# DeltaNet input stage on eight cores: key and value weights loaded as one piece ahead of the constants, another instruction order, and extra products on TensorE in planned gaps

## The edit

1. The k and v columns of each 128 rows of w_in are loaded by one DMA (1024 columns, rows of 2 KB in SBUF) where there were two of 512 columns, for the DeltaNet weights and, later, for those of the attention. TensorE's first product with keys or values waits for both. The first weight DMA is issued after the second block of x and not after the third.
2. SyncE waits for the key and value weights before it issues the constants, and with them all the later blocks of x.
3. Plan gets other durations, hold, SHIFT and SPREAD, so that the order of the DeltaNet stage is another one on every engine.
4. Where the plan sees TensorE idle for over 399 ns before a step that takes a PSUM bank, TensorE does extra products (identity by the identity repeated four times, 512 columns, written to the bank that the step then overwrites): 0.919 of the planned gap divided by 216 ns, at most 24. They stand behind the wait for the bank and ahead of the wait for the data.

```diff
--- before.py
+++ after.py
@@ -125,8 +125,9 @@
 
 
 
-    def __init__(self, pools, hold):
+    def __init__(self, pools, hold, fill_from=500.0, fill_part=0.0):
         self.steps = {}
+        self.fill_from, self.fill_part = fill_from, fill_part
         self.hold = hold
         self.pools = {p: [[0.0, ()] for _ in range(n)] for p, n in pools.items()}
 
@@ -134,7 +135,7 @@
         self.steps[key] = (engine, ns, rank, after, banks, table, late)
 
     def run(self):
-        self.order, self.engine, self.bank, self.freed, self.end = {}, {}, {}, {}, {}
+        self.order, self.engine, self.bank, self.freed, self.end, self.fill = {}, {}, {}, {}, {}, {}
         steps = self.steps
         left, follow = {}, {}
         for key, (engine, ns, rank, after, banks, table, late) in steps.items():
@@ -173,12 +174,16 @@
             if table is not None:
                 tab = table
             self.bank[key], self.freed[key] = [], []
+            free = clock[e]
             for p, held in banks:
                 pool = self.pools[p]
-                i = min((max([b[0]] + [self.end.get(k, 1e12) for k in b[1]]), i) for i, b in enumerate(pool))[1]
+                since, i = min((max([b[0]] + [self.end.get(k, 1e12) for k in b[1]]), i) for i, b in enumerate(pool))
+                free = max(free, since)
                 self.bank[key].append(i)
                 self.freed[key].extend(pool[i][1])
                 pool[i] = [t, tuple(held)]
+            if e == "pe" and banks and t - free > self.fill_from:
+                self.fill[key] = min(24, int(self.fill_part * (t - free) / 216.0))
             clock[e] = t + ns
             self.end[key] = t + ns + late
             self.order[e].append(key)
@@ -515,7 +520,7 @@
 
         return 4 * (tt - 2) + 3
 
-    plan = Plan({"proj": 2, "core": 6}, 746.282155)
+    plan = Plan({"proj": 2, "core": 6}, 481.180073, 399.143178, 0.918735)
     step = plan.step
     at = 0.5
     step(("hxl",), "sp", 100, at, [("xn", 3)], late=4500)
@@ -539,12 +544,12 @@
     step(("hln",), "act", 230, at + 0.2, [("hnm",)], table="exp")
     step(("hrx",), "act", 230, at + 0.2, [("hln",)], table="exp")
     step(("hmu",), "pool", 300, at + 0.2, [("hrx",)])
-    for w, late in (("g", 12000), ("k", 21500), ("v", 30000), ("q", 39000), ("z", 47000)):
+    for w, late in (("g", 12000), ("kv", 24000), ("q", 36000), ("z", 44000)):
         step(("wdn", w), "sp", 1, -20, late=late)
     for b in range(NB):
         tt = b // 4
         at = b - 6.5
-        step(("xl", b), "sp", 100, at, [("xn", x_before(b))] if b >= 5 else [], late=4500 if b > 4 else (6000, 10000, 12000, 14000, 24000)[b])
+        step(("xl", b), "sp", 100, at, [("xn", x_before(b))] if b >= 5 else [], late=4500 if b > 7 else (6000, 11000, 13500, 17000, 30500, 23000, 18500, 19000)[b])
         step(("sq", b), "act", 1060, at, [("xl", b), ("xT", b - 2), ("xn", b - 4)])
         step(("xln", b), "act", 210, at, [("sq", b)], table="exp")
         step(("xrs", b), "act", 210, at, [("xln", b)], table="exp")
@@ -570,7 +575,7 @@
         chains = tile_chains(tt)
         for i, cc in enumerate(chains):
             at = 4 * tt - 4.7 + 3.0 * i / len(chains)
-            ahead = ([("pj", tt, chains[i - 1])] if i else [("gb", tt)]) + [("wdn", "qkvz"[cc // 4])]
+            ahead = ([("pj", tt, chains[i - 1])] if i else [("gb", tt)]) + [("wdn", ("q", "kv", "kv", "z")[cc // 4])]
             if cc in ZC:
                 rz_free = [("rz", end_of_tile(tt))] if tt >= 3 else []
                 step(("pj", tt, cc), "pe", 2100, at, [("xnT", 4 * tt + 3)] + ahead + rz_free, banks=[("proj", [("zs", tt, cc)])])
@@ -696,27 +701,27 @@
 ...
     }
 
     def kind_of(key):
 
         return key[0] + str(key[2]) if key[0] in ("q", "ma", "mb", "ra", "rb", "le", "re") else key[0]
 
-    SHIFT = {"E1": 3.5273050, "E2": 0.5981657, "L0": 0.2632847, "M0": -3.5788553, ...}
-    SPREAD = {0: (-6.0236770, 7.2615438), 1: (-2.2963582, 3.1269642)}
+    SHIFT = {"E1": 2.6449620, "E2": -0.1654484, "L0": -0.4249564, "M0": -1.0119974, ...}
+    SPREAD = {0: (-3.9746814, 3.4781479), 1: (-3.1928402, 3.6164282)}
     CHAIN = ("pj", "hi", "st", "ho", "t0", "t1", "t2", "t3", "si", "vT", "vt", "sk", "zs")
 
     def rank_of(key, rank):
@@ -733,7 +738,7 @@
         plan.steps[key] = (engine, ns, rank_of(key, rank), after, held, table, late)
     plan.run()
     on = {e: tally("dn_" + e, plan.order[e]) for e in ("pe", "act", "dve", "pool")}
-    wdn_in = {w: sem("wdn_in_" + w) for w in "gkvqz"}
+    wdn_in = {w: sem("wdn_in_" + w) for w in ("g", "kv", "q", "z")}
     wdn_first = {}
     for tt in TTS:
         for cc in tile_chains(tt):
@@ -795,7 +800,7 @@
             if n >= 8 and (n - 8) % 4 == 0:
                 turn((n - 8) // 4)
 
-    wdf_in = {w: sem("wdf_in_" + w) for w in ("k", "v", "q")}
+    wdf_in = {w: sem("wdf_in_" + w) for w in ("kv", "q")}
     pos_in = sem("pos_in")
     rope_out = sem("rope_out")
     tab_in = [sem("tab_in%d" % i) for i in range(2)]
@@ -1108,6 +1113,10 @@
     def pe_bank_free(*key):
         for k in plan.freed[key]:
             P.wait_ge(*done(*k))
+        if plan.fill.get(key) and key != ("xT", 0):
+            bank = {"proj": proj_ps, "core": core_ps}[plan.steps[key][4][0][0]][plan.bank[key][0]]
+            for _ in range(plan.fill[key]):
+                P.matmul(bank[:, :].rearrange("p (h t) -> p h t", h=4), lhsT=identb, rhs=identb.unsqueeze(1).broadcast_to([128, 4, 128]), start=True, stop=True)
 
     def pe_xT(b):
         pT = as_bf(proj_bank("xT", b))
@@ -1133,7 +1142,7 @@
         wcol = 1536 + (cc - 12) * 128 if cc in ZC else cc * 128
         w = "qkvz"[cc // 4]
         if w in "kv" and wdn_first[w] == (tt, cc):
-            P.wait_ge(wdn_in[w], 16 * 8)
+            P.wait_ge(wdn_in["kv"], 16 * 8)
         pe_bank_free("pj", tt, cc)
         P.wait_ge(*done("xnT", 4 * tt + 3))
         for k in range(8):
@@ -1432,7 +1441,7 @@
         if tt >= 0 and n == df_first[tt]:
             P.wait_ge(xs_in[tt % 2], 16 * (tt // 2 + 1))
         if n == 0:
-            P.wait_ge(wdf_in["k"], 16 * 8)
+            P.wait_ge(wdf_in["kv"], 16 * 8)
         if (tt, cc) == (1, 0):
             P.wait_ge(wdf_in["q"], 16 * 8)
         if n >= 4:
@@ -1460,7 +1469,7 @@
     def pe_df_values(b):
         tt, j = b // 4, b % 4
         if b == 0:
-            P.wait_ge(wdf_in["v"], 16 * 8)
+            P.wait_ge(wdf_in["kv"], 16 * 8)
         if b >= 2:
             P.wait_ge(df_act.sem, df_act.at["v", b - 2])
         else:
@@ -2640,29 +2649,29 @@
     POOL_STEPS = {"hq2": pool_hq2, "hmu": pool_hmu, "hrz": pool_hrz, "hi": pool_hi, "ho": pool_ho, "sk": pool_q2, "R0": pool_R0, "g6": pool_g6, "tc": pool_tc, "rz": pool_rz}
 
     def pool_wdn(w, k):
-        c0, n = {"q": (0, 512), "k": (512, 512), "v": (1024, 512), "z": (1536, 512)}[w]
+        c0, n = {"q": (0, 512), "kv": (512, 1024), "z": (1536, 512)}[w]
         G.dma_start(out=Wdn[:, k * 2056 + c0:k * 2056 + c0 + n], in_=w_in[k * 128:(k + 1) * 128, c0:c0 + n]).then_inc(wdn_in[w], 16)
 
     def pool_wdf(w, k):
-        c0 = {"k": 512, "v": 1024, "q": 0}[w]
-        G.dma_start(out=Wdf[:, k * 1536 + c0:k * 1536 + c0 + 512], in_=w_in[k * 128:(k + 1) * 128, 2056 + c0:2056 + c0 + 512]).then_inc(wdf_in[w], 16)
+        c0, n = {"q": (0, 512), "kv": (512, 1024)}[w]
+        G.dma_start(out=Wdf[:, k * 1536 + c0:k * 1536 + c0 + n], in_=w_in[k * 128:(k + 1) * 128, 2056 + c0:2056 + c0 + n]).then_inc(wdf_in[w], 16)
 
     LAST_PJ = ("pj", 7, tile_chains(7)[-1])
 
     def pool_dn():
 
 
-        after = [(w, k) for w in "kvq" for k in range(8)]
+        after = [(w, k) for w in ("kv", "q") for k in range(8)]
         for n, (kind, *i) in enumerate(plan.order["pool"]):
             if plan.end[plan.order["pool"][n]] > plan.end[LAST_PJ] + 3000:
                 for w, k in after[:3]:
-                    if after[0] == ("k", 0):
+                    if after[0] == ("kv", 0):
                         G.wait_ge(*done(*LAST_PJ))
                         pool_df_x(0)
                     pool_wdf(*after.pop(0))
             POOL_STEPS[kind](*i)
         for w, k in after:
-            if (w, k) == ("k", 0):
+            if (w, k) == ("kv", 0):
                 G.wait_ge(*done(*LAST_PJ))
                 pool_df_x(0)
             pool_wdf(w, k)
@@ -2712,8 +2721,8 @@
         G.memset(S32[:], 0.0).then_inc(pool_setup, 1)
         G.memset(Sbf[1][:], 0.0).then_inc(pool_setup, 1)
         G.dma_start(out=Wg[:], in_=w_gate[:, :]).then_inc(wdn_in["g"], 16)
-        G.wait_ge(*x_loaded(2))
-        for w in "kvqz":
+        G.wait_ge(*x_loaded(1))
+        for w in ("kv", "q", "z"):
             for k in range(8):
                 pool_wdn(w, k)
         pool_dn()
@@ -2806,6 +2815,7 @@
         for b in range(1, 4):
             sp_load(b)
         SP.dma_start(out=pp[:], in_=pp_d[:, :]).then_inc(pp_in, 16)
+        SP.wait_ge(wdn_in["kv"], 16 * 8)
         SP.dma_start(out=cf[:], in_=cf_d[:, :]).then_inc(const_in, 16)
```

(3 more changed lines are left out.)

## What the kernel has to compute

```python
proj = rms_norm(h, norm1_w) @ w_in
dq, dk, dv, dz, da, db, fq, fk, fv = jnp.split(proj, IN_SPLITS, axis=-1)
qkv = silu(causal_dwconv(concat([dq, dk, dv]), dn_conv_w))        # four taps
cq, ck, cv = jnp.split(qkv, (DN_QK, 2 * DN_QK), axis=-1)          # 4 heads of 128
g = -exp(dn_a_log) * softplus(da + dn_dt_bias);  beta = sigmoid(db)
o_a = gated_delta_rule(l2_norm(cq), l2_norm(ck), cv, g, beta)     # chunked, with a triangular solve in each chunk
o_a = rms_norm(o_a, dn_norm_w) * silu(dz)
# state:  S_t = exp(g_t) (I - beta_t k_t k_t^T) S_{t-1} + beta_t k_t v_t^T,  o_t = S_t^T q_t / sqrt(dk)
o_b = diff_attention(q_b, k_b, v_b, lam)                          # softmax(q1 k1^T) - lam softmax(q2 k2^T)
h = h + concat(o_a, o_b) @ w_out
u = causal_dwconv(rms_norm(h, norm2_w) @ w_up, ffn_conv_w, ffn_conv_b)
gate, up = jnp.split(u, 2, axis=-1)
h = h + (silu(gate) * up) @ w_down
```

## Where the time went without the edit

| | |
|---|---|
| median of 3 runs | 1688.59 us (1686.34 to 1690.75) |
| the profiled execution's own time | 1686.96 us |
| span of its slowest core, core 4 | 1685.4 us (cores: 1671.6 to 1685.4) |
| mean granted TensorE clock of core 4 | 0.964 |
| busy over the span | PE 91%, ACT 70%, DVE 68%, POOL 19% |
| chain that ended last | PE 54%, DVE 21%, ACT 16%, DMA 5%, issue 2%, POOL 2% |

### One profiled run, no edit

How to read it: one execution, slowest core, us unless ns; L and a number is a source line. 1 busy time by engine, 2 the same in 40 slices (tenths; PEclk the granted TensorE clock), 3 DMA queues, 4 the chain that set the end, 5 groups by cost and what they waited for, 6 DMA issues and landing times.

```text
span 1685.4 us, 30583 instructions; the slowest of 8 cores (1671.6 to 1685.4 us)
## 1 busy us (share of the span) xinstructions
PE 1539.1 (91%) x11988; PEld 960.5 (57%) x11988; DVE 1146.5 (68%) x2355; ACT 1183.3 (70%) x2280; POOL 328.4 (19%) x478
## 2 busy tenths in 40 slices
PE   1789899889888898999989999999999999999998
PEld 1466676667676676444456655564455555655554
DVE  1979989898989997334442433326687776877775
ACT  3678887988888878556789999994544443644443
POOL 4343323333323425100030000201030000100000
PEclk9889988999999989999999999999999999999999
DMA  9610220112010005333290000406896113532221
GB/s 225 116 60 1 76 76 1 38 39 76 1 51 1 27 1 98 83 94 96 73 158 16 2 2 1 89 1 192 216 191 156 69 65 101 113 95 76 76 76 63
DMA packets 61108, 126.05 MB, mean 75 GB/s; under 512 B 19976, under 2 KB 32264, under 8 KB 58916
## 3 DMA queue, kind: packets, MB, share of 16 engines
q1 hardware_dynamic: 34436, 78.96, 14.8%
q0 software_dynamic: 26528, 45.14, 14.4%
HBM read 110.69 MB, written 34.60 MB: 86 GB/s over the span
## 4 chain that ended last, share of the span: by engine, by line
PE 54%; DVE 21%; ACT 16%; DMA 5%; issue 2%; POOL 2%; SPq 0%; DVEq 0%; ACTq 0%; POOLq 0%
PE ffps L72 25%; DVE acc L84 6%; PE coreps L72 6%; ACT PT L111 5%; PE pO L72 5%; PE dfps L72 5%; PE slot L72 4%; PE projps L72 3%; DVE MR L80 3%; PE dfv L72 3%; DVE uacc L84 3%; ACT E L111 2%; ACT MR L111 2%; DVE acc L88 2%; PE wops L72 1%
## 5 line engine op out<-in xcount | busy, mean ns | idle before, releaser
L111 ACT ACTIVATE uacc<-ffps,pp_s 128x384 f32<-128x384 f32 (+1 forms) x264 | 165.2, 635 | 241.8 <-PE ffps L72 206.3
L111 ACT ACTIVATE PT<-slot 128x1024 bf16<-128x1024 f32 (+1 forms) x304 | 278.4, 1035 | 11.7 <-PE slot L72 10.9
L84 DVE SCALAR_TENSOR_TENSOR uacc<-ffps,pp_s,uacc 128x384 f32<-128x384 f32 (+1 forms) x528 | 270.7, 565 | 19.5 <-ACT uacc L111 19.5
L72 PE MATMUL projps<-xnT,wbuf 128*128 128x512 bf16 x768 | 196.5, 404 | 15.3 <-DMA wbuf<-w_in 14.1
L84 DVE SCALAR_TENSOR_TENSOR acc<-stg,pp_s,acc 128x512 f32<-128x512 f32 x240 | 190.5, 808 | 1.0
L72 PE MATMUL coreps<-MR,L 128*128 128x256 f32 (+3 forms) x896 | 153.5, 295 | 33.3 <-DVE MR L80 7.8
L111 ACT ACTIVATE MR<-coreps 128x256 fp32r<-128x256 f32 (+1 forms) x320 | 135.4, 444 | 41.9 <-DVE MR L80 19.6
L72 PE MATMUL pO<-Vd,PT 128*128 128x129 bf16 x1744 | 155.4, 223 | 6.6 <-DVE PT L80 2.5
L72 PE MATMUL ffps<-Wd,act 128*128 128x512 bf16 x704 | 155.3, 381 | 3.1 <-DVE act L80 3.1
L72 PE MATMUL ffps<-hnT,wup 128*128 128x386 bf16 (+2 forms) x1056 | 156.0, 309 | 1.5 <-DVE uacc L84 1.5
L72 PEld LDWEIGHTS coreps<-MR,L 128*128 128x128 f32 (+2 forms) x896 | 117.9, 187 | 58.2 <-DVE MR L80 13.8
(11 more groups left out here) (259 smaller groups left out, 2683.8 us busy)
## 6 DMA issues: line engine op xcount, KB each, us to landing
out<-ht SPq DMA_DIRECT2D x48, 512.0 KB, 3.5
ht<-out SPq DMA_DIRECT2D x32, 512.0 KB, 3.6
xt<-xl SPq DMA_DIRECT2D x24, 512.0 KB, 3.7
xs<-xnT SPq DMA_DIRECT2D x8, 1024.0 KB, 5.0
wbuf<-w_in POOLq DMA_DIRECT2D x56, 128.0 KB, 13.9
xr<-xl POOLq DMA_DIRECT2D x11, 512.0 KB, 7.6
Wd<-w_down POOLq DMA_DIRECT2D x22, 256.0 KB, 14.6
wup<-w_up POOLq DMA_DIRECT2D x16, 352.0 KB, 35.0
```

The costliest lines, as they stand in the source:

```text
L72: return self.on(self.engine.matmul(*a, **k), last)
L84: return self.on(self.engine.scalar_tensor_tensor(*a, **k), last)
L111: return self.on(self.engine.activation(*a, **k), last)
```

## A guess before measuring

The prediction took the weights to bound the start, then VectorE and TensorE together the DeltaNet stage. From 1688.6 us it took 8 for the earlier start and 4 for products and order: about 1677 us, range 1663 to 1692.

## Measured

About level: a run takes 0.39% more time than it did.

The changed kernel takes 1697.3 us against 1690.7 us (medians of 20 runs each). The ratio is 1.0039, with a 95% interval of 1.0024 to 1.0054: 0.39% slower, 6.6 us.

What follows compares the result with a forecast made beforehand.

Steps and rivals of the forecast that it cites:

- The weights come 8 us earlier: At the start, key and value weights land at 29 to 34 us instead of 39.8, TensorE beginning 8 us earlier.
- The constants land near 42 us, ahead of the first chunk work at 60 us: At the start, behind the key and value weights, the constants land near 42 us, ahead of first chunk work at 60.
- Those 8 us should reach the end: Through the DeltaNet stage, bound by its engines, the 8 us earlier start carries to the end, saving 8 us.
- 4 us for products and new order: In the DeltaNet stage, extra products raising TensorE's clock and the new order save 4 us in all, the least certain term.
- Its way to a slower kernel: In the DeltaNet stage the order fits worse, each of eight tiles ending 2 us later, 1697 us; chance of slower 0.18.

## Afterwards

### Why the prediction was wrong

The prediction was 1677 us, faster, with a range of 1663 to 1692 us; the kernel came out 0.39% slower, 6.6 us, at 1697.3 us.

**Main cause.** SyncE's wait for the key and value weights holds back everything behind it in its queue: not only the constants, but also the later blocks of x and the 80 KB of halo rows (the 20 rows of x that lie just ahead of the segments). Those rows were issued at 36.7 us instead of 18.3 and landed at 54.4. In the new order ScalarE takes their square ahead of its first copy of a projection (in the old one behind it), so it stood 9.3 us (8.2 to 10.2 us on the eight cores), TensorE filled its banks and stopped, and the first convolution tap came at 56.2 us instead of 43.5. With this one load issued ahead of the wait, nothing else changed, the kernel took 0.9994 of the time before (0.9983 to 1.0004), against 1.0039 with the change as it was. With the new loads alone, in the old order and with no extra products, it took 1.0051 (1.0035 to 1.0067): the loads alone account for the loss, there through another load behind the wait, a later block of x for which ScalarE stood 22.6 us. Taking out the wait alone doesn't cure it: 1.0024 (0.9997 to 1.0050), since keys and values, for which TensorE now waits together, then land at 45.6 us.

**"The weights come 8 us earlier" held, with 6.3 us.** The first projection began at 32.9 us instead of 39.2 (medians over cores), within the 29 to 34 us forecast. That they come early because nothing else is loaded beside them held too: without SyncE's wait they came at 45.6 us. "DMA: Bandwidth & Descriptors" of the Trainium skill, in "Issuing engines are not separate DMA queues", says that DMAs begun by different engines run on the same 16 DMA engines and interleave; the runs agree, as GpSimd's weights land 12.7 us later when SyncE's loads run beside them.

**"The constants land near 42 us, ahead of the first chunk work at 60 us" is the step that failed.** The time was near (VectorE went on at 44.3 us), but their first user is not the chunk work. VectorE makes a constant tile from them ahead of the gates, and stood 17.5 us for it; the gates held one of two projection banks. Issuing the constants ahead of the wait too, with the halo's rows, took a further 0.21% (3.5 us) off. And the step looked only at the constants, not at what is queued behind them, which cost more, 0.45% (7.6 us). Both could be read ahead of time: in the program, a wait for all constants ahead of VectorE's first gate step; in the trace before, SyncE's issues in order, with the halo's rows behind the constants. The plan that fixes the order didn't foresee it either: it has the halo's rows land 4.5 us after their issue (`late=4500` in the diff), where they took 17.7 us and were issued 18 us later.

**"Those 8 us should reach the end" failed as well.** With constants and halo rows issued ahead of the wait, weights at 33.0 us and the first tap at 37.1, the kernel took 0.9973 of the time before. With all loads as before and a first tap at 42.0, but the same order and products, it took 0.9970. So 5 us at the first tap were worth nothing at the end that these intervals (each about 0.13% either way) can show: in both, TensorE next waits for the query and gate weights, until 60.6 and 61.1 us on the cores shown, for the halo's projection. Of the 0.69% that the new loads cost in the changed kernel, 0.45% go back to the halo's rows, 0.21% to the constants, and 0.03% are left: the earlier weights themselves gained nothing that can be seen.

**"4 us for products and new order" held in sum.** With all loads as before the two saved 0.30%, 5.1 us (0.9970). But they are two opposite terms: the new order alone costs 0.29%, 4.9 us (1.0029), and the products give back 0.59%, 10.0 us, which the prediction did not see apart, so that the sum came near by luck. Its way to a slower kernel was an order that fits worse with products in its way, at 1697 us; the order did fit worse, but the products paid, and the loss came from the loads. That the measured time is 1697.3 us is luck too. The parts nearly add up: 0.51% for the loads, less 0.30%, is 0.21%, against the 0.39% measured (0.24 to 0.54). Whether the rest comes from the new order's place for the halo's square, or is chance, stays open: the intervals allow either.

### What to carry to other kernels

A wait in the queue of an engine that issues DMAs delays everything behind it; list what stands there, and find the first user of each, before the wait is costed by what it frees. Here an 80 KB load behind the wait cost 7.6 us, and the 2 MB of earlier weights gained nothing that could be measured. When the instruction order is planned ahead of time, such a wait belongs into the plan too, with the landing times that it leads to. An earlier first operation is worth only what the next wait on the path leaves of it: here the following weights, for which TensorE stood until about 60 us whether the first tap came at 37.1 or at 42.0 us.

### What the runs showed of the hardware

Extra products paid more than expected. The changed kernel has 118 of them (166 products of the identity by 512 columns in the DeltaNet stage, against 48 before), 47 of them ahead of 30 us. With the loads of before they were worth 10.0 us (in the changed kernel 9.3), and the last product of the chunk work with the state came at 669.1 instead of 677.5 us; the granted clock from 80 to 260 us, a mean over the cores, rose from 0.911 to 0.946, so more of the stretch went at 2.4 GHz and less at 1.2. In the changed kernel TensorE, busy 3.13 and 3.59 of 10 us from 30 to 50 us, fell to a clock of 0.67 and 0.50. "TensorE: Matmul & The Clock Gate" of the Trainium skill, in "HAM oscillation — how this bites in real kernels", describes waits for data that let the clock fall, so that the work behind them starts slow. The trace agrees: behind each of the two later stops eight products of 512 columns took 3.59 us, at a clock near 0.50, where eight of the same width at 60.4 us, at a clock of 1.00, took 1.90 us. The 47 products ahead of 30 us don't carry the clock over such a stop. Which of the products bring the gain was not tried.

Rows of 2 KB in place of 1 KB cut the weights' packets in the first 75 us by 24% (4752 to 3600) but their share of the DMA engines' time only from 41.9% to 40.8% (to 40.4% in the kernel before with the new loads alone, where the other queue moves the same 8.38 MB as before). With the same bytes, fewer and longer packets took nearly the same time; with the old loads in the new order the share was 43.6%, so that the size of the small difference stays open.
